# Layer A's causal mask: added to the scores by VectorE instead of multiplied in by TensorE

## The chip, the cores and the metric

The kernel runs on one core of a Trainium2 chip. The metric is the device time of one execution in microseconds (us); several executions are timed and their median is given. One further execution was taken by the hardware profiler, and every row below comes from that one.

The names of the profile are used throughout: PE is TensorE's matrix products, PEld its weight loads, DVE is VectorE, ACT is ScalarE, SP issues the weight transfers.

## What is computed

The program is four layers in a row on 256 tokens of width 1024, batch 1. The change lies in the first of them, a differential attention with 8 heads of two 64-wide components each:

```python
def block(args):
    i, qb1, qb2 = args
    qpos = i * QB + jnp.arange(QB)                 # QB = 128 queries
    mask = kpos[None, :] <= qpos[:, None]

    def probs(qb, k):
        s = jnp.einsum('bhqd,bshd->bhqs', qb, k).astype(jnp.float32) * scale
        return jax.nn.softmax(jnp.where(mask, s, -jnp.inf), axis=-1)

    a = probs(qb1, k1) - lam * probs(qb2, k2)
    return jnp.einsum('bhqs,bshe->bhqe', a.astype(v.dtype), v)
```

Of a head, the first 128 queries see keys 0 to 127 and the last 128 queries see keys 0 to 255. Only two 128x128 blocks for each component are cut by the diagonal: keys 0 to 127 for the first queries, and keys 128 to 255 for the last. The rest of the program (projections, a second attention, a recurrent layer, two wide feed-forward layers) is not touched.

## The kernel before

**Weights.** All weight matrices are streamed in 288 pieces of 128 rows by 1024 columns through four buffers `raw`. ScalarE rounds a piece to `w_hi` (`act_hi`, line 398), VectorE writes the remainder `w_lo` (`dve_lo`, line 411), and TensorE multiplies a piece in two banks, each with four products by `w_hi` and two by `w_lo` (all products go through the helper at line 433, all transposes through line 442). TensorE waits for `hi` of a piece before its first product and for `lo` before the fifth.

**Layer A.** Nothing is scheduled at run time: each engine has a written program (`pe_a`, `act_a`, `dve_a`), and runs it in that order. The first twelve pieces give queries and keys. Then a loop over ten steps runs the heads, one quarter of a projection before and after each head's work so that TensorE has products to do while a head's softmax is made. In step h, in this order:

- TensorE (`pe_a`): the scores of head h into one of two pairs of PSUM banks (`pe_a_scores`), the transposes of head h-2's mixed probabilities (`pe_a_mixed`), the value products of head h-4 (`pe_a_values`), then two projection quarters. In step 9 the transposes of the first features (`pe_a_features(0)`) come between.
- VectorE (`dve_a`): the mixing of head h-1 (`dve_a_mixed`, lines 1094 to 1103), the row maxima of head h (`dve_a_peak`, line 1084 twice, then line 1087), the output of head h-4 (line 1109), and `w_lo` of two pieces, with other steps between them.
- ScalarE (`act_a`): the copy of head h-2's transposed probabilities (line 1063), `w_hi` of a piece, the exponentials of head h (`act_a_probs`, line 1073 four times, each with its sum), `w_hi` of the next piece.

So a head goes round three engines: maxima on VectorE, exponentials on ScalarE, the split `w_hi` behind them on ScalarE, the split `w_lo` behind that on VectorE, the mixing, and then the maxima of the next head.

**The mask.** `pe_a_scores` opens each head's accumulation with two products (`mask_diagonal`, one for each component): a table of 0 and -1e30 times the identity, written to both diagonal blocks, over which the score products accumulate. The table `causal_r` is a rounded copy of a constant, made once by ScalarE at line 1208. The second attention has its own mask products with another table and keeps them.

Of the kernel before, what the change touches and what calls it, by code (L numbers as in the profile page):

```python
# [9 lines left out]
ALU = mybir.AluOpType  # L10
ACT = mybir.ActivationFunctionType
AX = mybir.AxisListType

P = 128
# [272 lines left out]
def build(nc, a, out):  # L287
    pe = Engine(nc, nc.tensor, "pe")
    act = Engine(nc, nc.scalar, "act")
    dve = Engine(nc, nc.vector, "dve")  # L290
# [22 lines left out]
    def over_scr(name, at, *shape):  # L313
        return nc.alloc_sbuf_tensor_at(name, [P, *shape], F32R, offset=scr_at + 4 * at)
# [18 lines left out]
    def c_(name, lo=0, hi=None):  # L333
        at, n = CONST[name]
        return const[:, at + lo:at + (n if hi is None else hi)]
# [5 lines left out]
    def view(buf, at, *dims):  # L341
        n = 1
        for d in dims:
            n *= d
        v = buf[:, at:at + n]
        if len(dims) == 1:
            return v
        names = "abcd"[:len(dims)]
        return v.rearrange(f"p ({' '.join(names)}) -> p {' '.join(names)}",
                           **{m: d for m, d in zip(names[1:], dims[1:])})  # L350
# [36 lines left out]
    def act_hi():  # L387

        i = act.turn
        act.turn += 1  # L390
        if i >= n_pieces:
            return
        act.q.wait_ge(arrived[i % RAW], 16 * (i // RAW + 1))
        if held_before[i] is not None:
            act.wait_ge(pe, "used", held_before[i])
        if i in feat_free:
            act.wait_ge(pe, *feat_free[i])
        act.q.activation(w_hi[slot[i]][:, :], raw[i % RAW][:, :], ACT.Copy).then_inc(act.done, act.mark("hi", i))  # L398
# [32 lines left out]
    def mm(o, lhs, rhs, start=True, stop=True, loose=False):  # L431
        kw = {"skip_group_check": True} if loose else {}
        return pe.q.matmul(o, lhs, rhs, start=start, stop=stop, **kw)  # L433
# [86 lines left out]
    def act_token_half(name, c, dst, pair, norm=None):  # L520
        act.wait_ge(pe, "half0", name, c)
        scale = 1.0
        if norm:
            act.wait_ge(act, "rstd", norm, 0)
            scale = norm_rstd[norm][0]
        act.q.activation(dst[:, 0], psum[:, 2 * pair, :], ACT.Copy, scale=scale).then_inc(
            act.done, act.mark("ev", name, c))
# [347 lines left out]
    mixed = [view(scr, 4352 + i * 384, 384) for i in range(2)]  # L875
    mixed_t = [view(scr, 5120 + i * 384, 384) for i in range(2)]
    rope = [view(scr, 5888 + i * 512, 4, ST, 8, ROT // 2) for i in range(2)]
    ident_r, causal_r = over_scr("ident_r", 6912, P), over_scr("causal_r", 7040, P)
    head_sq = [view(scr, 6 * P + i * 1024, ST, S) for i in range(2)]
    qk_sum, qk_rstd = tiny(4, ST, 8), tiny(4, ST, 8)  # L880
    turns = tiny(2, 4, ST, ROT // 2)
    qt, kt = feat[:, 0:8, :], feat[:, 8:16, :]
# [12 lines left out]
    def a_chunk(c):  # L895
        return proj[:, :, A_COLS[c] * NC:(A_COLS[c] + 1) * NC]
# [62 lines left out]
    def act_a_square(c):  # L959
        for step in evicted("A", c):  # L960
            act.wait_ge(*step)
        if c >= 2:
            act.wait_ge(dve, "A.qk_sum", c - 2)
        act.q.activation(qk_sq[c % 2], a_chunk(c), ACT.Square).then_inc(act.done, act.mark("A.qk_sq", c))

    def act_a_rstd(c):

        act.wait_ge(dve, "A.qk_sum", c)
        if c % 2:
            act_rstd(qk_sum[:, c], DA_DIM, qk_rstd[:, c], "A.qk", c)  # L970
        else:
            act_rstd(qk_sum[:, c], 1, qk_rstd[:, c], "A.qk", c, eps=eps64)

    def act_a_turned(c):
        act.wait_ge(pe, "A.turned", c)
        act.q.activation(a_feat(c)[:, :, 0:P], b4(A_TURN_BANK[c]), ACT.Copy, scale=qk_col[:, c % 2:c % 2 + 1]).then_inc(
            act.done, act.mark("A.qkT", c))
# [30 lines left out]
    def mask_diagonal(scores, unit, mask):  # L1008

        return mm(scores.rearrange("p (j n) -> p j n", n=P)[:, 0:3:2, :], unit[:, :],  # L1010
                  mask[:, :].unsqueeze(1).broadcast_to([P, 2, P]), True, False, True)

    def pe_a_scores(h):
        sc = sets[h % 2]
        for c in (0, 1) if h < 4 else (2, 3):
            pe.wait_ge(act, "A.qkT", c)
            pe.wait_ge(dve, "A.qkT", c)
        pe.wait_ge(act, "A.causal")
        if h >= 2:
            pe.wait_ge(act, "A.probs", h - 2)  # L1020
        for c in range(2):
            mask_diagonal(sc[:, c, 0:384], ident_r, causal_r)
        rows = [slice(64 * c, 64 * c + 64) for c in range(2)]
        for g in (0, 64):
            for c, r in enumerate(rows):
                mm(sc[g:g + 64, c, 0:P], qt[r, h, g:g + 64], kt[r, h, 0:P], False, False, True)
        for g in (0, 64):
            for c, r in enumerate(rows):
                last = mm(sc[g:g + 64, c, P:3 * P], qt[r, h, P + g:P + g + 64], kt[r, h, 0:S], False, True, True)
        last.then_inc(pe.done, pe.mark("A.scores", h))  # L1030
# [47 lines left out]
    def dve_a_peak(h):  # L1078
        z, sc, g = h % 2, sets[h % 2], 2 * (h % 4)
        dve.wait_ge(pe, "A.scores", h)  # L1080
        if h % 4 == 0:
            dve.wait_ge(act, "rstd", "A.qk", 2 * (h // 4))
        for t in range(ST):
            last = dve.q.tensor_reduce(peak[z][:, t, :], sc[:, :, tile_cols[t]], AX.X, ALU.max)
        last.then_inc(dve.done, dve.mark("A.max", h))
        dve.wait_ge(dve, "A.max", h)
        dve.q.scalar_tensor_tensor(peak[z], peak[z], -1.0, qk_rstd[:, 2 * (h // 4), :, g:g + 2], ALU.mult,
                                   ALU.mult).then_inc(dve.done, dve.mark("A.peak", h))
# [110 lines left out]
    def act_a():  # L1199
        act_hi()  # L1200
        act_token_half("A", 0, a_chunk(0), 0, "na")
        act_hi()
        act_a_square(0)
        act_hi()
        act_a_rstd(0)
        act.q.wait_ge(in_gain, 32)
        act.q.activation(ident_r[:, :], ident, ACT.Copy)
        act.q.activation(causal_r[:, :], c_("causal_neg"), ACT.Copy).then_inc(act.done, act.mark("A.causal"))
        act_hi()
        act_hi()  # L1210
        act_token_half("A", 1, a_chunk(1), 1, "na")
        act_hi()
        act_a_square(1)
        act_hi()
        act_a_rstd(1)
        act.wait_ge(dve, "A.lam_s")
        act.q.activation(lam_e, lam_s, ACT.Exp).then_inc(act.done, act.mark("A.lam_e"))
        act_hi()
        act.wait_ge(dve, "A.qk_col")
        act_a_turned(0)  # L1220
        act_hi()
        act_token_half("A", 2, a_chunk(2), 0, "na")
        act_a_quarter(0)
        act_a_turned(1)
        ya = [(u2_t, lambda k: sub_gain)]
        for step in range(DA_HEADS + 2):
            if step == 2:
                act_a_turned(2)
            if step == 9:
                act_feature("ya", 0, ya)  # L1230
                act_token_half("A", 7, a_chunk(7), 0, "na")
                act_a_pair_rstd(1)
            if step == 7:
                act.q.preload_act_table_set("silu_and_others")
            if 2 <= step:
                act_a_mixed(step - 2)
            if step == 0:
                act_a_square(2)
            if step == 2:
                act_a_square(3)  # L1240
            if step < 9:
                act_a_quarter(2 * step + 1)
            if step == 0:
                act_a_rstd(2)
            if step == 2:
                act_a_rstd(3)
            if step == 3:
                act_a_turned(3)
            if step < DA_HEADS:
                act_a_probs(step)  # L1250
            if step < 9:
                act_a_quarter(2 * step + 2)
            if step in (6, 8):
                act_a_pair_square(step // 2 - 3)
            elif step == 7:
                act_a_pair_rstd(0)
        act_hi()
        act_a_gate_end()
        act_feature("ya", 1, ya)
        act_hi()  # L1260
        act_a_pair_square(2)
        act.q.preload_act_table_set("natural_log_exp_and_others")
        act_hi()
        act_a_pair_rstd(2)
        act_hi()
        act_a_pair_square(3)
        act_hi()
        act_a_pair_rstd(3)
        act_feature("ya", 2, ya)
        act_feature("ya", 3, ya)  # L1270
        act_hi()
        act_hi()
        for _ in range(2):
            act_hi()
        for kk in range(2):
            act_feature("nb", kk, NB)
# [2644 lines left out]
```

## Time and profile before

| | |
|---|---|
| median of 3 timed executions | 948.66 us (948.6 to 948.98) |
| the profiled execution, its own time | 950.42 us |
| its span, first to last instruction | 948.7 us |
| TensorE's granted clock, mean | 0.999 of full speed |
| instructions | 17189 |

The span is what the profile's rows divide up; 1.7 us of the profiled execution's own time lie outside it. Busy time of an engine counts the instructions of its datapath only. A row in brackets such as [0.71 <-DVE small L1087] says how long the engine had been idle before the instruction, and what ended the idle time. Products are pipelined, so the time that a product takes from TensorE is the distance from its start to the next start, not its own duration.

### The profile page before, as it was taken

Reading aid. Unit: us, or ns where it says so; the run is one execution under the profiler, and the core shown is the slowest. Engines: PE = TensorE matmul, PEld = TensorE weight load, DVE = VectorE, ACT = ScalarE, POOL = GpSimd, SP = SyncE. Lnnn points to the kernel's source line nnn. Section 1 sums busy time; section 2 is a strip of 40 time slices with the busy share of each in tenths; the row PEclk is TensorE's granted clock in tenths of the full one; section 3 lists DMA queues with packets and bytes.
Section 4 is the critical chain, followed back from the end, with each engine's and each line's share of the span. In section 5 each row is a group of like instructions: output and inputs, shape, how many; then the busy total and the mean of one; then the engine's idle time right before and its main releaser. Section 6 shows DMA issues by size and latency. Waiting matters only on the chain.

```text
span 948.7 us, 17189 instructions
## 1 busy us (share of the span) xinstructions
PE 936.5 (99%) x6988; PEld 813.6 (86%) x6988; DVE 756.8 (80%) x1214; ACT 623.8 (66%) x1046; POOL 15.5 (2%) x28
## 2 busy tenths in 40 slices
PE   9999999999999999999999999999999999999997
PEld 7878789988889987889888888899888888888886
DVE  5787678555867998787999888877877779988885
ACT  6666767347766775577766666777456777666664
POOL 0000000000000000000000000004000000000000
PEclk9999999999999999999999999999999999999999
DMA  8734454743254444354676665645545637766651
GB/s 304 255 115 148 142 165 143 228 145 120 89 178 115 153 120 128 90 182 133 196 226 218 188 191 180 198 135 155 158 121 166 204 114 214 214 207 186 198 189 55
DMA packets 44654, 158.07 MB, mean 167 GB/s; under 512 B 4896, under 2 KB 6432, under 8 KB 44576
## 3 DMA queue, kind: packets, MB, share of 16 engines
q1 hardware_dynamic: 43568, 154.29, 52.5%
q0 software_dynamic: 576, 2.10, 0.6%
q8 instruction: 55, 0.90, 0.4%
q10 hardware_dynamic: 432, 0.59, 0.2%
q14 instruction: 23, 0.19, 0.1%
HBM read 155.91 MB, written 1.05 MB: 165 GB/s over the span
## 4 chain that ended last, share of the span: by engine, by line
PE 90%; ACT 4%; DVE 4%; DMA 1%; issue 0%; ACTq 0%; DVEq 0%
PE psum L433 88%; PE psum L442 2%; DVE w_lo L411 1%; ACT w_hi L398 1%; DMA raw<-in_pieces 1%; ACT scr L3158 0%; ACT normed L574 0%; DVE scr L3168 0%; DVE scr L3476 0%; ACT u_both L2980 0%; DVE scr L3150 0%; DVE scr L3144 0%; ACT L3268 0%; DVE feat L3470 0%; ACT scr L3453 0%
## 5 line engine op out<-in xcount | busy, mean ns | idle before, releaser
L411 DVE TENSOR_TENSOR w_lo<-raw,w_hi 128x1024 fp32r<-128x1024 f32 x241 | 290.9, 1219 | 43.1 <-ACT w_hi L398 42.6
L398 ACT ACTIVATE w_hi<-raw 128x1024 fp32r<-128x1024 f32 x241 | 249.8, 1052 | 41.7 <-PE psum L433 32.6
L433 PE MATMUL psum<-w_hi,u_hi 128*128 128x512 f32 x336 | 135.5, 404 | 0.6 <-ACT w_hi L784 0.3
L433 PE MATMUL psum<-w_hi,u_lo 128*128 128x512 f32 x336 | 130.9, 391 | 0.0
L433 PE MATMUL psum<-u_both,w_hi 128*128 128x512 f32 (+1 forms) x544 | 125.6, 378 | 0.0
L433 PEld LDWEIGHTS psum<-u_both,w_hi 128*128 128x128 f32 x544 | 97.6, 188 | 19.8 <-ACT w_hi L398 1.6
L433 PE MATMUL psum<-w_lo,u_hi 128*128 128x512 f32 x336 | 103.8, 390 | 0.0
L433 PE MATMUL psum<-u_hi,w_hi 128*128 128x256 f32 x320 | 81.7, 288 | 0.0
L433 PE MATMUL psum<-u_lo,w_hi 128*128 128x256 f32 x320 | 80.0, 283 | 0.0
L433 PEld LDWEIGHTS psum<-w_hi,u_hi 128*128 128x128 f32 x336 | 63.1, 188 | 15.4 <-issue 2.5
L3168 DVE SCALAR_TENSOR_TENSOR scr<-scr,cols 128x255 f32<-128x255 f32 (+1 forms) x176 | 73.5, 478 | 2.5 <-ACT scr L3158 2.3
L433 PE MATMUL psum<-u_both,w_early 128*128 128x256 f32 (+1 forms) x416 | 73.9, 325 | 1.3 <-ACT w_early L398 1.3
L433 PEld LDWEIGHTS psum<-w_lo,u_hi 128*128 128x128 f32 x336 | 63.0, 188 | 13.9 <-DVE w_lo L411 0.3
L3139 ACT ACTIVATE scr<-psum 128x512 f32<-128x512 f32 x44 | 26.0, 591 | 72.3 <-PE psum L433 72.1
L433 PEld LDWEIGHTS psum<-w_hi,u_lo 128*128 128x128 f32 x336 | 63.2, 188 | 11.7
L3158 ACT ACTIVATE scr<-scr,cols 128x256 f32<-128x256 f32 x88 | 48.2, 595 | 37.1 <-DVE scr L3150 37.1
L433 PEld LDWEIGHTS psum<-u_both,w_early 128*128 128x128 f32 x416 | 63.4, 189 | 9.8 <-ACT w_early L398 2.2
L433 PE MATMUL psum<-u_both,w_lo 128*128 128x256 f32 x512 | 68.2, 283 | 0.0
L433 PEld LDWEIGHTS psum<-u_both,w_lo 128*128 128x128 f32 x512 | 65.7, 191 | 1.8
L433 PEld LDWEIGHTS psum<-u_hi,w_hi 128*128 128x128 f32 x320 | 61.1, 191 | 1.1 <-issue 0.6
L433 PEld LDWEIGHTS psum<-u_lo,w_hi 128*128 128x128 f32 x320 | 61.2, 191 | 0.1
L411 DVE TENSOR_TENSOR w_early<-raw,w_early 128x1024 fp32r<-128x1024 f32 x46 | 56.0, 1218 | 0.7 <-ACT w_early L398 0.7
(338 smaller groups left out, 1593.4 us busy)
## 6 DMA issues: line engine op xcount, KB each, us to landing
raw<-in_pieces SPq DMA_DIRECT2D x287, 512.0 KB, 3.8
post_gain<-in_norm_gains POOLq DMA_DIRECT2D x4, 512.0 KB, 4.0
x_res<-in_x SPq DMA_DIRECT2D x4, 256.0 KB, 5.6
const<-in_table SPq DMA_DIRECT2D x1, 928.0 KB, 6.6
out_x<-x_res SPq DMA_DIRECT2D x1, 512.0 KB, 2.6
cols<-in_cols SPq DMA_DIRECT2D x1, 384.0 KB, 6.5
raw<-in_pieces ACTq DMA_DIRECT2D x1, 256.0 KB, 5.0
raw<-in_pieces SPq DMA_DIRECT2D x1, 256.0 KB, 4.7
```

What stands on the lines that cost most here:

```text
L398: act.q.activation(w_hi[slot[i]][:, :], raw[i % RAW][:, :], ACT.Copy).then_inc(act.done, act.mark("hi", i))
L411: dve.q.tensor_tensor(w_lo[slot[i]][:, :], raw[i % RAW][:, :], w_hi[slot[i]][:, :].bitcast(F32), ALU.subtract).then_inc(dve.done, dve.mark ...
L433: return pe.q.matmul(o, lhs, rhs, start=start, stop=stop, **kw)
L442: return pe.q.transpose(o, src, ident[0:n, 0:n])
L3139: act.q.activation(up_sum[j % 2], psum[:, bank:bank + 2, 0:S], ACT.Copy).then_inc(act.done, act.mark("up", l, j))
L3158: last = act.q.activation(conv[j % 2][:, i, :], up_sum[j % 2][:, i, :], ACT.Identity, scale=col(f"tap2_{l}", j + i * FT), bias=col(f"bias_ ...
L3168: dve.q.scalar_tensor_tensor(conv[j % 2][:, i, back:], up_sum[j % 2][:, i, 0:S - back], col(f"tap{tap}_{l}", j + i * FT), conv[j % 2][:, i ...
```

## The change

The two mask products of a head go, with the wait for their table and ScalarE's copy that made it. The first score product of each block now opens the accumulation. VectorE adds the constant table to both diagonal blocks of both components, in place in PSUM, with one instruction of 128x512 elements per head, and then waits for its own instruction before the row maxima.

```diff
@@ -875,7 +875,7 @@
-    ident_r, causal_r = over_scr("ident_r", 6912, P), over_scr("causal_r", 7040, P)
+    ident_r = over_scr("ident_r", 6912, P)
@@ -1015,15 +1015,12 @@
-        pe.wait_ge(act, "A.causal")
         if h >= 2:
             pe.wait_ge(act, "A.probs", h - 2)
-        for c in range(2):
-            mask_diagonal(sc[:, c, 0:384], ident_r, causal_r)
         rows = [slice(64 * c, 64 * c + 64) for c in range(2)]
         for g in (0, 64):
             for c, r in enumerate(rows):
-                mm(sc[g:g + 64, c, 0:P], qt[r, h, g:g + 64], kt[r, h, 0:P], False, False, True)
+                mm(sc[g:g + 64, c, 0:P], qt[r, h, g:g + 64], kt[r, h, 0:P], True, False, True)
@@ -1080,6 +1077,10 @@
         if h % 4 == 0:
             dve.wait_ge(act, "rstd", "A.qk", 2 * (h // 4))
+        diagonal = sc[:, :, 0:384].rearrange("p c (j n) -> p c j n", n=P)[:, :, 0:3:2, :]
+        dve.q.tensor_tensor(diagonal, diagonal, c_("causal_neg").unsqueeze(1).unsqueeze(1).broadcast_to([P, 2, 2, P]),
+                            ALU.add).then_inc(dve.done, dve.mark("A.masked", h))
+        dve.wait_ge(dve, "A.masked", h)
         for t in range(ST):
             last = dve.q.tensor_reduce(peak[z][:, t, :], sc[:, :, tile_cols[t]], AX.X, ALU.max)
@@ -1205,7 +1206,6 @@
         act.q.activation(ident_r[:, :], ident, ACT.Copy)
-        act.q.activation(causal_r[:, :], c_("causal_neg"), ACT.Copy).then_inc(act.done, act.mark("A.causal"))
```

On TensorE, at the scores of a head (here `feat` holds queries and keys, `causal_r` the mask table and `ident_r` the identity), the difference reads, - for before and + for now:

```order
 L433 MATMUL psum<-w_hi,u_lo 128x512
 L433 MATMUL psum<-w_lo,u_hi 128x512 x2
-L433 MATMUL psum<-causal_r,ident_r 128x2x128 x2
 L433 MATMUL psum<-feat 64x128 x4
 L433 MATMUL psum<-feat 64x256 x4
```

The score products now stand directly behind the last `w_lo` products of the quarter ahead of them.

On VectorE, at the maxima of head 0, between the split of a piece and the sums of squares (line 986):

```order
 L411 TENSOR_TENSOR w_lo<-raw,w_hi 128x1024
 L981 TENSOR_SCALAR feat<-psum,par 128x4x128
-L1084 TENSOR_REDUCE small<-psum 128x2 x2
-L1087 SCALAR_TENSOR_TENSOR small<-small 128x4
+L1081 TENSOR_TENSOR psum<-psum,const 128x4x128
+L1085 TENSOR_REDUCE small<-psum 128x2 x2
+L1088 SCALAR_TENSOR_TENSOR small<-small 128x4
 L986 TENSOR_REDUCE small<-scr 128x16
 L411 TENSOR_TENSOR w_lo<-raw,w_hi 128x1024
```

One instruction came in ahead of the maxima; the others kept their order, under line numbers one higher. On ScalarE one copy is gone, and the exponentials' line 1073 is now 1070.

## Rows read from the trace of the kernel before

**Rows 1.** The page, part 1: busy us (share of the span), instructions, by engine.

```profile
PE 936.5 (99%) x6988; PEld 813.6 (86%) x6988; DVE 756.8 (80%) x1214; ACT 623.8 (66%) x1046; POOL 15.5 (2%) x28
```

**Rows 2.** Busy time in three stretches of the head loop: stretch, length, engines, clock, DMA.

```profile
60.40:75.50 15.10, 15.10 (x102) 12.01 (x100) 14.55 (x29) 11.07 (x28) 0.00 (x0) 1.00 0.40 135
75.50:98.70 23.20, 23.20 (x160) 18.67 (x158) 16.54 (x33) 15.91 (x38) 0.00 (x0) 1.00 0.52 155
98.70:113.50 14.80, 14.80 (x93) 12.38 (x93) 9.96 (x21) 10.84 (x21) 0.00 (x0) 1.00 0.41 116
```

**Rows 3.** Timeline of TensorE at head 0: start us, us, instruction (equal neighbours merged).

```profile
45.72 0.61 PE L433 MATMUL psum<-w_lo,u_hi 128*128 128x512 f32 x2
46.17 0.40 PE L433 MATMUL psum<-causal_r,ident_r 128*128 128x256 f32 x2
46.50 0.88 PE L433 MATMUL psum<-feat 64*64 64x128 f32 x16
```

**Rows 4.** Timeline of TensorE in a later layer, `w_lo` products directly before 64-wide ones.

```profile
352.75 0.62 PE L433 MATMUL psum<-w_lo,u_hi 128*128 128x512 f32 x2
353.30 0.51 PE L433 MATMUL psum<-scr 64*64 64x64 f32 x19
```

**Rows 5.** VectorE's groups by line and shape: busy us, mean ns, idle before.

```profile
L715 DVE TENSOR_TENSOR x_res<-psum,x_res 128x512 f32<-128x512 f32 x8 | 5.3, 685 | 2.7 <-PE psum L433 2.7
L993 DVE TENSOR_TENSOR big<-big,small 128x1024 f32<-128x1024 f32 x2 | 2.4, 1222 | 0.0
```

**Rows 6.** Timeline of VectorE at the maxima of head 0.

```profile
47.45 1.02 DVE L1084 TENSOR_REDUCE small<-psum 128x2 f32<-128x256 f32 x2 [2.14 <-PE psum L433]
48.50 0.16 DVE L1087 SCALAR_TENSOR_TENSOR small<-small 128x4 f32<-128x4 f32 x1
48.58 1.21 DVE L986 TENSOR_REDUCE small<-scr 128x16 f32<-128x1024 f32 x1
```

**Rows 7.** Timeline of VectorE: heads 2 and 3, and the stretch of head 7's mixing.

```profile
60.66 0.75 DVE L981 TENSOR_SCALAR feat<-psum,par 128x512 f32<-128x512 f32 x1 [1.71 <-PE psum L442]
61.33 1.22 DVE L411 TENSOR_TENSOR w_lo<-raw,w_hi 128x1024 fp32r<-128x1024 f32 x1
...
72.88 0.16 DVE L1087 SCALAR_TENSOR_TENSOR small<-small 128x4 f32<-128x4 f32 x1
...
108.53 1.23 DVE L411 TENSOR_TENSOR w_lo<-raw,w_hi 128x1024 fp32r<-128x1024 f32 x1 [3.65 <-ACT w_hi L398]
...
112.27 0.69 DVE L1144 TENSOR_TENSOR normed<-normed,small 128x512 f32<-128x512 f32 x1
112.87 1.22 DVE L411 TENSOR_TENSOR w_lo<-raw,w_hi 128x1024 fp32r<-128x1024 f32 x1
```

**Rows 8.** Timeline of ScalarE: first exponentials of heads 1, 3, 4, 6, and two splits.

```profile
56.86 0.46 ACT L1073 ACTIVATE scr<-psum,small 128x128 f32<-128x128 f32 x1 [0.46 <-DVE small L1087]
...
58.83 1.07 ACT L398 ACTIVATE w_hi<-raw 128x1024 fp32r<-128x1024 f32 x1
...
73.44 0.45 ACT L1073 ACTIVATE scr<-psum,small 128x128 f32<-128x128 f32 x1
...
80.00 0.46 ACT L1073 ACTIVATE scr<-psum,small 128x128 f32<-128x128 f32 x1 [0.71 <-DVE small L1087]
...
94.48 0.45 ACT L1073 ACTIVATE scr<-psum,small 128x128 f32<-128x128 f32 x1
...
100.79 0.49 ACT L1063 ACTIVATE scr<-psum 128x384 f32<-128x384 f32 x1 [1.47 <-PE psum L433]
...
103.47 0.69 ACT L921 ACTIVATE big<-psum,small 128x512 f32<-128x512 f32 x1 [0.66 <-PE psum L433]
...
107.44 1.06 ACT L398 ACTIVATE w_hi<-raw 128x1024 fp32r<-128x1024 f32 x1
```

**Rows 9.** Timeline of TensorE at the end of the head loop.

```profile
110.66 0.62 PE L433 MATMUL psum<-w_lo,u_hi 128*128 128x512 f32 x2
...
113.47 0.60 PE L442 MATMUL psum<-first,normed 128*128 128x128 f32 x4
```

## The prediction

> **What bounds the kernel now.** I read the page's busy shares first. TensorE is busy 99% of the span, VectorE 80%, ScalarE 66% [rows 1]; whatever lets TensorE start the next product earlier shortens the program, unless it then has to wait for somebody. So the second view is busy time by stage, over the stretch in which the change lies: from 60.40 to 113.50 us TensorE has not one gap, at full granted clock, while VectorE is busy 14.55 of 15.10 us in the part around heads 2 and 3, and much less behind it [rows 2]. The reader is to see two things there: TensorE is the bound, and VectorE, which is to get the work, is for 15 us nearly as full. The third view is the timelines of the three engines, to find how late VectorE and ScalarE may come before TensorE stands still. That decides the sum.
>
> **What TensorE is relieved of.** At head 0 the last two `w_lo` products start at 45.72, the mask products at 46.17 and the scores at 46.50 [rows 3]. From the `w_lo` products to the scores it is 0.78 us. Without the masks it is not 0.45: where such a pair stands directly before 64-wide products, as the scores are, the distance is 0.55 (352.75 to 353.30) [rows 4], so a tenth of a microsecond belongs to the change of shape and stays. The saving is 0.78 - 0.55 = 0.23 us per head, 8 x 0.235 = 1.88 us for all. The bounds are 0.23 and 0.33, the distance from masks to scores, which would be 2.6 us. I take 0.235, since rows 4 have the very neighbours that the changed program has. Head 2's masks stand behind transposes, and I count them alike. The scores' own products cost what they did; that the first one opens the accumulation adds none.
>
> **What ScalarE is relieved of.** One copy of 128x128 in the early pieces, and one wait of TensorE for it. It made nobody wait, and I count it at nothing; its cover is the lead of the splits over TensorE. No DMA and no step of any queue moves.
>
> **What VectorE gets.** Per head one addition of 128x512 elements, in place in PSUM, and a wait for its own end. No row of the trace has VectorE writing to PSUM. The nearest is the addition of a PSUM bank to x, 128x512: 685 ns [rows 5]. Its lower bound is what follows below for an instruction without a wait, 0.60; its upper bound is 1.22 us, the row of twice as many elements, as if reading and writing the same memory took a pass each. I take 0.69, the nearest row. The wait: the row maxima of head 0 start at 47.45, take 1.02 together, and line 1087, which waits for them, starts at 48.50, 0.03 us after their end; the next instruction, which waits for nothing, starts 0.08 us later, while line 1087 is still in its 0.16 us [rows 6]. So a wait shows the instruction's whole length plus 0.03, and the addition costs the chain 0.72 us per head (bounds 0.60 and 1.25).
>
> The Trainium skill speaks against that price: "VectorE: DVE Perf Modes", section "The DRAIN you can't avoid", has an instruction start only when the pipe of the one before has emptied, with or without a semaphore, so that the semaphore costs nothing extra. The trace differs: line 1087, which waits, starts 0.03 us behind the end of the instruction before it, and line 986, which does not, 0.08 us ahead of that end [rows 6]. By that rule an addition would cost the chain 0.60 us, which is the first rival below. On writing to PSUM the Trainium skill's page "PSUM — Partial Sum Buffer", section "Specifications (TRN2)", gives VectorE 1.04 ns per element where elements are not sent in pairs, an estimate of 512 x 1.04 = 0.53 us of streaming in one pass, by which the addition is no longer than the forecast takes it; no row here shows such a write.
>
> **Where it lies.** In time VectorE has room for 8 x 0.72 = 5.8 us. But the maxima stand on a ring: maxima of a head, its exponentials on ScalarE, the split behind them on ScalarE, the split behind that on VectorE, the mixing, the next head's maxima. Queued behind the new wait on VectorE are the maxima and all the splits `w_lo` behind them; ScalarE waits for the maxima, with the splits `w_hi` queued behind its exponentials; TensorE waits for both splits. I follow the ring, in absolute times:
>
> Head 0: VectorE idled 2.14 us for TensorE's scores [rows 6], which now come 0.23 earlier; the addition puts the maxima at -0.23 + 0.72 = +0.49. Head 1: everything between is a chain of waits, so +0.49 + 0.72 = +1.21. ScalarE indeed waited for line 1087 there (56.86, 0.46 us idle), and its split at 58.83 moves to 60.04 and ends at 61.11 [rows 8]. VectorE idled 1.71 us at 60.66 for transposes of TensorE [rows 7] and makes up most of its delay; its split at 61.33, which needs ScalarE's, starts at 61.14, or -0.19. From there it ran almost without a pause [rows 2], so two more additions count in full: line 1087 of head 3 ended at 72.88 + 0.16 = 73.04 [rows 7], now 73.04 - 0.19 + 1.44 = 74.29, and head 3's exponentials start at 74.33 instead of 73.44 [rows 8]. Head 4's started at 80.00, when line 1087 let them: a lap of the ring of 6.56 us, now 7.28. Two more laps bring head 6 to 74.33 + 3 x 7.28 = 96.17 instead of 94.48 [rows 8]. From there to the split at 107.44 ScalarE took 12.96 us, with 1.47 and 0.66 idle for TensorE [rows 8]. TensorE is earlier now and ScalarE later, so both idle times vanish: 96.17 + 10.83 = 107.00, or -0.44.
>
> TensorE by then would be at -1.88. VectorE's split that waits for this one (108.53, 3.65 us idle before it [rows 7]) ends at 109.76 - 0.44; its products start at 110.66 [rows 9], 0.90 behind, so TensorE can gain at most 0.44 + 0.90 = 1.34. On VectorE's queue line 1144 follows without a pause and ends at 112.27 + 0.69 = 112.96 [rows 7]; the transposes of its result start at 113.47 [rows 9], 0.51 behind. With 0.03 for the handing over, TensorE can gain 0.44 + 0.51 - 0.03 = 0.92. **Of 1.88 us saved, 0.92 remain**, and TensorE has a new gap or two, 1 us together, between 109 and 113 us. Behind it VectorE and ScalarE wait for TensorE again, and the rest of the program follows with this shift. The profiled execution would go from 950.42 (span 948.7) to about 949.5 (span 947.8); the median of the timed runs stands 1.76 below the profiled one, and 948.66 - 0.92 gives 947.7.
>
> With a for the addition's cost, seven additions lie on the ring before the place that decides: gain = 0.92 - 7 x (a - 0.72), at most 1.88. It is 1.88 at 0.58 and nothing at 0.85.
>
> **Rivals.** First, the wait is free. Instructions of 128x512 without one start 0.60 us apart (112.27 to 112.87 [rows 7]). With a = 0.60 the gain is 0.92 + 0.84 = 1.76: 946.9. For it: the ring is read from one execution, and slack that I missed has the same effect. Against it: rows 6. Chance 0.20. Second, the gain is eaten: a near 0.85, or one engine's idle time that I counted as vanishing stays; the result is 948.66 within half a microsecond. Chance 0.15. Third, slower: writing back into the PSUM bank that is read takes a second pass, a = 1.25. Then the ring's lap is 6.56 + 1.25 = 7.81 us and the sum is -0.92 + 7 x 0.53 = +2.8: 951.5. It is slower from a = 0.85 on. For it: no row shows such a write. Against: every 128x512 row with PSUM on one side reads alike. Chance 0.09. Fourth, the masks cost their whole 0.33 and the ring has room: -2.6, 946.1. Rows 4 speak against the first half, the ring against the second. Chance 0.04. My forecast keeps 0.52.
>
> **The numbers.** The likeliest is 947.7. The range 946.7 to 949.3 holds the forecast, the free wait and the eaten gain, 0.87 together; the slower rival and the whole saving stay outside. A measurement of this kernel can tell some 0.2%, 1.9 us, from no change, and the whole saving on TensorE is just that. So faster by more is the fourth rival and the tip of the first, 0.05; slower by more is the third where a is over 1.12, 0.06; within it 0.89.
>
> **What would show it.** Right: the sixteen mask products gone; the scores 0.55 us behind the `w_lo` products; the addition's row at 0.69 us with the maxima 0.72 behind its start; ScalarE's idle times for TensorE in heads 3 to 7 gone; exponentials of head 6 near 96.2; a gap of TensorE near 110 to 113 us released by `w_lo` and by line 1144 (now 1145). Wrong: an addition of a microsecond or more; no gap there and a span shorter by 1.9 us; or a gap earlier, at heads 3 to 6, which would mean that a split's lead was less than I read.

## The result, and the profile after

| | before | after |
|---|---|---|
| median of the executions timed side by side | 949.18 us | 950.54 us (950.29 to 951.29) |
| ratio after / before, 95% interval | | 1.0015 [1.0008, 1.0021] |
| the profiled execution, its own time | 950.42 us | 950.29 us |
| its span | 948.7 us | 948.9 us |
| TensorE's granted clock | 0.999 | 0.999 |
| instructions | 17189 | 17164 |

The changed kernel is slower, by 1.36 us between the medians. The forecast was a gain of 0.92 us and a range up to 949.3.

The page of after, part 1 (busy us, share of the span, instructions), beside [rows 1]:

```profile
PE 935.4 (99%) x6972; PEld 810.3 (85%) x6972; DVE 761.7 (80%) x1222; ACT 623.9 (66%) x1045; POOL 15.5 (2%) x28
```

TensorE lost sixteen products and is busy 1.1 us less, VectorE gained eight instructions and is busy 4.9 us more. Nothing of this says that the program got longer. The stretches of [rows 2] do. Columns: stretch, length, busy us and instructions of PE, PEld, DVE, ACT and POOL, clock, DMA share, GB/s.

```profile
60.40:75.50 15.10, 13.81 (x95) 10.39 (x92) 14.06 (x29) 10.11 (x23) 0.00 (x0) 1.00 0.49 140
75.50:98.70 23.20, 23.03 (x150) 17.87 (x151) 19.19 (x37) 15.24 (x40) 0.00 (x0) 1.00 0.47 136
98.70:113.50 14.80, 14.80 (x88) 11.95 (x87) 10.65 (x21) 13.27 (x25) 0.00 (x0) 1.00 0.45 136
```

In the first stretch TensorE was busy 15.10 of 15.10 us before; now 13.81. In the last, where the prediction put the gap, it is busy throughout. So the loss is early (a first stop, at 58.5, lies even ahead of these stretches), and the list of TensorE's waits in the whole span of after names it (columns: engine and line that waited, what ended the wait: us in all, times, longest):

```profile
PE psum L433 <- DVE big L533: 2.2, 2, 1.3
...
PE psum L433 <- DVE big L1110: 1.2, 1, 1.2
```

The second row was there before, under line 1109. The first is new: two waits for line 533. That line is no split. It is the read-out of a finished projection chunk: VectorE copies the chunk's second PSUM bank, scaled, to SBUF (`dve_token_half`), and TensorE may not start the next chunk in that bank until this has been done. The timeline of TensorE in after, from head 0's scores to the second wait (start us, us, instruction, idle time and what ended it):

```profile
45.48 0.61 PE L433 MATMUL psum<-w_lo,u_hi 128*128 128x512 f32 x2
46.03 0.88 PE L433 MATMUL psum<-feat 64*64 64x128 f32 x16
...
57.07 0.61 PE L433 MATMUL psum<-w_lo,u_hi 128*128 128x512 f32 x2
58.53 0.50 PE L433 MATMUL psum<-w_hi,u_hi 128*128 128x512 f32 x1 [0.85 <-DVE big L533]
58.87 0.39 PE L433 MATMUL psum<-w_hi,u_lo 128*128 128x512 f32 x1
...
75.67 0.51 PE L433 MATMUL psum<-w_hi,u_hi 128*128 128x512 f32 x1 [1.33 <-DVE big L533]
76.01 0.39 PE L433 MATMUL psum<-w_hi,u_lo 128*128 128x512 f32 x1
```

The reader is to see that both stops come at the first product of a bank. VectorE's queue at those two places, in after:

```profile
55.87 0.69 DVE L1081 TENSOR_TENSOR psum<-psum,const 128x512 f32<-128x512 f32 x1
56.60 1.02 DVE L1085 TENSOR_REDUCE small<-psum 128x2 f32<-128x256 f32 x2
57.65 0.16 DVE L1088 SCALAR_TENSOR_TENSOR small<-small 128x4 f32<-128x4 f32 x1
57.73 0.74 DVE L533 TENSOR_SCALAR big<-psum,small 128x512 f32<-128x512 f32 x1
...
73.00 0.69 DVE L1081 TENSOR_TENSOR psum<-psum,const 128x512 f32<-128x512 f32 x1
73.73 1.02 DVE L1085 TENSOR_REDUCE small<-psum 128x2 f32<-128x256 f32 x2
...
74.87 0.74 DVE L533 TENSOR_SCALAR big<-psum,small 128x512 f32<-128x512 f32 x1
```

Addition, maxima, line 1088, read-out: the read-out stands behind the maxima, in heads 1 and 3, and so behind the new addition and its wait. It ends at 58.47 and at 75.61, and TensorE starts 0.06 us later both times. Before, the same two read-outs on VectorE:

```profile
57.07 0.75 DVE L533 TENSOR_SCALAR big<-psum,small 128x512 f32<-128x512 f32 x1 [0.25 <-PE psum L433]
...
72.97 0.74 DVE L533 TENSOR_SCALAR big<-psum,small 128x512 f32<-128x512 f32 x1
```

and the products that needed them, on TensorE:

```profile
58.23 0.39 PE L433 MATMUL psum<-w_hi,u_hi 128*128 128x512 f32 x1
...
74.04 0.39 PE L433 MATMUL psum<-w_hi,u_hi 128*128 128x512 f32 x1
```

They ended at 57.82 and 73.71, and TensorE started at 58.23 and 74.04. The leads were 0.41 and 0.33 us, less than one addition. They leave no trace in a view of waits, since nobody waited.

How far TensorE stands from before, at the same instruction (starts in us; the shifts are taken from unrounded times):

| instruction at, before | after | shift |
|---|---|---|
| first projection product, 8.49 | 8.24 | -0.25 |
| scores of head 0, 46.50 | 46.03 | -0.47 |
| 53.20, ahead of the first stop | 52.50 | -0.70 |
| 58.45, the product behind the first stop | 58.87 | +0.41 |
| 67.81 | 67.93 | +0.13 |
| 74.27, the product behind the second stop | 76.01 | +1.74 |
| 98.66 | 99.65 | +0.98 |
| 132.12, end of layer A | 133.43 | +1.31 |

The first row is an accident of the two profiled executions: nothing is changed ahead of it. From there to the end of the layer the shift grows by 1.56 us. Of this -1.86 are the eight heads' mask products, 0.23 at the scores of each. The rest, 3.4 us, is lost: 1.11 at the first stop, 1.61 at the second, 0.19 at 61.6, 0.13 at 90.6, where the next read-out is late, and 0.38 at the last transposes of the layer, which stand at 132.55 (131.37 before). No trace shows what caused this last piece: VectorE's line 1145, whose result those transposes need, started 0.47 us behind the end of the instruction ahead of it, against 0.11 in before. Of the kernels below only the one that adds the mask twice has it too, so it need not belong to the change.

The two spans differ by only 0.2 us. The traced execution of before lost about 1 us between 655 and 720 us, in a later layer: at 664.8, 686.9 and 697.0 the shift of after falls by 0.29, 0.26 and 0.46, and that of the kernel without masks (below) falls by as much at the same places. TensorE was busy 77.88 us in before from 640 to 720, against 78.51 in after. The medians do not contain that: the shift grew by 1.56 over the layer, or 1.18 without the last 0.38, and the medians differ by 1.36.

### The profile page after: what moved, and what is told of

Same layout as the page of the kernel before. It is cut to its first block, busy times and chain, and to the rows that moved or that the text cites. A ratio compares the mean times of both kernels' runs of the same rounds, so it can differ in the third digit from the quotient of the medians.

```text
span 948.9 us, 17164 instructions
## 1 busy us (share of the span) xinstructions
PE 935.4 (99%) x6972; PEld 810.3 (85%) x6972; DVE 761.7 (80%) x1222; ACT 623.9 (66%) x1045; POOL 15.5 (2%) x28
## 4 chain that ended last, share of the span: by engine, by line
PE 88%; DVE 6%; ACT 5%; DMA 0%; issue 0%; ACTq 0%; DVEq 0%
PE psum L433 85%; PE psum L442 2%; DVE w_lo L411 1%; ACT w_hi L398 1%; DMA raw<-in_pieces 0%; ACT scr L3158 0%; ACT normed L574 0%; DVE small L1085 0%; DVE scr L3168 0%; DVE scr L3476 0%; ACT u_both L2980 0%; DVE scr L3150 0%; DVE scr L3144 0%; DVE psum L1081 0%; ACT L3268 0%
```

## The experiments

All ratios are to the kernel before on the same chip, with 95% intervals.

**Theories.** One: the two read-outs behind the addition cost more than the masks gave. Rival: the ring of the prediction is slower than read, and the splits behind it hold TensorE. A second rival: an addition in PSUM disturbs TensorE by itself.

### The read-outs moved to ScalarE

After, with the second bank of chunks 3, 4 and 5 read out by ScalarE right behind the first. VectorE keeps the addition.

```diff
-        return [(act, "ev", "A", c)] if c == 6 else evicted("A", c)
+        return [(act, "ev", "A", c)] if 3 <= c <= 6 else evicted("A", c)
...
-                act_token_half("A", c, a_chunk(c), 0, "na")
+                for b in range(2):
+                    act.wait_ge(pe, f"half{b}", "A", c)
+                    act.q.activation(a_chunk(c)[:, b], psum[:, b, :], ACT.Copy, scale=norm_rstd["na"][b]).then_inc(
...
-        if n % 4 == 3 and n < 12:
-            dve_token_half("A", 3 + n // 4, a_chunk(3 + n // 4), 0, "na")
```

> The changed kernel, with the second bank of projection chunks 3, 4 and 5 read out of PSUM by ScalarE (behind the first bank, which it reads already) instead of by VectorE behind the row maxima; VectorE keeps the mask's addition. Theory (the time went into TensorE waiting for VectorE's read-outs, which stand behind the addition): the gaps near 58.5 and 75.7 us are gone, 1.1 and 1.6 us come back, and the ring of the prediction is what is left: 0.9 to 1.4 us faster than before (ratio 0.9985 to 0.999). Rival (the splits or the ring itself took it, the read-outs are only where it shows): the waits come back elsewhere before 100 us, and the time stays 1 to 1.5 us above before (1.001 to 1.0015).

Measured: 949.25 beside 949.35 us, 0.9997 [0.9988, 1.0006]. TensorE at the two places, and where it stops now:

```profile
57.54 0.39 PE L433 MATMUL psum<-w_hi,u_hi 128*128 128x512 f32 x1
...
61.56 0.52 PE L442 MATMUL psum<-first,scr 128*128 128x128 f32 x3 [0.81 <-ACT feat L977]
...
73.73 0.39 PE L433 MATMUL psum<-w_hi,u_hi 128*128 128x512 f32 x1
...
103.08 0.47 PE L433 MATMUL psum<-w_hi,u_hi 128*128 128x512 f32 x1 [0.89 <-ACT big L921]
```

Both stops are gone with the additions still in place: the slowdown of the change goes with them. But the 1.88 us do not come out: the time is 0.1 us below before, where 0.9 to 1.4 were expected. ScalarE's own read-outs are late now: line 977, the features, behind a late split, and line 921, the gates of chunk 6, behind two copies and splits. So the rival has a part: the ring does hold TensorE, by other read-outs.

The same move without the addition, in the kernel before, is the control:

> The kernel before (masks on TensorE), with the second bank of projection chunks 3, 4 and 5 read out by ScalarE instead of VectorE: the control of the first experiment's other half. Theory: before, those read-outs were ready 0.3 to 0.4 us ahead of TensorE, so moving them gains nothing: 0.9997 to 1.0003. Rival (the move is a gain in its own right, and the first experiment's return came from that): 0.5 us faster or more.

Measured: 949.38 beside 949.26 us, 1.0002 [0.9993, 1.0011]. The move by itself gives and costs nothing that can be measured.

### What TensorE's half is worth

After without the addition; layer A's causal mask is left out.

```diff
-        diagonal = sc[:, :, 0:384].rearrange("p c (j n) -> p c j n", n=P)[:, :, 0:3:2, :]
-        dve.q.tensor_tensor(diagonal, diagonal, c_("causal_neg").unsqueeze(1).unsqueeze(1).broadcast_to([P, 2, 2, P]),
-                            ALU.add).then_inc(dve.done, dve.mark("A.masked", h))
-        dve.wait_ge(dve, "A.masked", h)
```

> The changed kernel without the addition: no mask at all, neither on TensorE nor on VectorE (what it leaves out is the causal mask of layer A). It measures TensorE's saving alone. Theory: 8 x 0.235 = 1.9 us saved, less 0.2 to 0.4 at the read-out of chunk 4, whose lead over TensorE was only 0.33 us: 1.5 to 1.7 us faster than before (0.9982 to 0.9984). Rival (the saving of a head is smaller than worked out, or the score products that open the accumulation cost something): under 1 us, and the scores start more than 0.33 us behind the last w_lo product.

Measured: 947.52 beside 949.35 us, 0.9981 [0.9972, 0.999]. That is 1.83 us, a little more than expected. In its trace the shift goes from -0.30 at 8 us to -1.85 at 98.66: of the saving, 0.2 went at 60.8 and 0.15 at 74. A faster TensorE uses up the leads by itself.

### What VectorE's half costs

Before, with those four lines added, so that the mask is added twice and TensorE keeps its products.

> The kernel before, with its mask products on TensorE, and the addition on VectorE besides (the masked entries get it twice). It measures the addition's harm alone. Theory: TensorE waits 0.9 us at the read-out of chunk 3 and 1.2 us at that of chunk 4, with a little at chunk 5: 2.1 to 2.6 us slower than before (1.0022 to 1.0027). Rival (the ring of the prediction alone, seven additions less the slack): 0.9 to 1.0 us slower, with TensorE's waits between 107 and 115 us.

Measured: 951.92 beside 949.35 us, 1.003 [1.0018, 1.0041], or 2.57 us. TensorE in that trace:

```profile
58.36 0.50 PE L433 MATMUL psum<-w_hi,u_hi 128*128 128x512 f32 x1 [0.62 <-DVE big L533]
...
75.49 0.51 PE L433 MATMUL psum<-w_hi,u_hi 128*128 128x512 f32 x1 [1.02 <-DVE big L533]
```

The same two stops come from the addition alone, shorter because TensorE comes later. The two halves by themselves, -1.83 and +2.57, make +0.74, against +1.36 for the change. That difference is within the noise of the three ratios, but the traces show it at the two stops: they put TensorE back by 0.89 and 1.30 us here, by 1.11 and 1.61 in after. The halves do not add up, since the saving lengthens the same waits.

### Which heads: late or early

The mask on VectorE for heads 4 to 7 alone, behind both read-outs that stopped TensorE (that of chunk 5 is still to come); heads 0 to 3 keep the products.

```diff
-        for c in range(2):
-            mask_diagonal(sc[:, c, 0:384], ident_r, causal_r)
+        if h < 4:
+            for c in range(2):
+                mask_diagonal(sc[:, c, 0:384], ident_r, causal_r)
...
+        if h >= 4:
+            diagonal = sc[:, :, 0:384].rearrange("p c (j n) -> p c j n", n=P)[:, :, 0:3:2, :]
```

> Heads 0 to 3 keep the mask products on TensorE, heads 4 to 7 get the addition on VectorE. Theory (the harm is done at heads 1 and 3, where VectorE is full and a read-out follows the maxima): 4 x 0.235 = 0.94 saved, 0.2 to 0.4 lost at the read-out of chunk 5: 0.5 to 0.8 us faster than before (0.9992 to 0.9995). Rival (each addition costs about the same wherever it stands, 3.3 us over eight heads): half of the change's loss, 0.7 us slower.

Measured: 948.7 beside 949.35 us, 0.9994 [0.9985, 1.0003]. At the read-out of chunk 5, at 88.66, TensorE falls back by 0.30 us, as expected. The opposite, heads 0 to 3 on VectorE:

> The reverse: heads 0 to 3 get the addition on VectorE, heads 4 to 7 keep the mask products, the read-outs stay where they were. Theory (the harm is done at heads 1 and 3): the changed kernel's trace up to head 4 carries over, 1.9 to 2.3 us slower than before (1.002 to 1.0024), more than the change itself. Rival (every addition costs alike): 0.7 us slower.

Measured: 951.04 beside 949.26 us, 1.0021 [1.0012, 1.003]. The waits of TensorE in that trace, from 40 to 135 us:

```profile
PE psum L433 <- DVE big L533: 2.2, 2, 1.3
PE psum L433 <- DVE big L1115: 1.2, 1, 1.2
PE psum L433 <- DVE u_lo L659: 0.2, 1, 0.2
```

The early half has the whole loss and more, +1.78 us, somewhat less than was expected; the late half, with the same additions, is 0.65 us below before, though its interval holds 1. That falls in with the first theory. An addition that disturbed TensorE wherever it stands would have shown in both.

Late heads with the read-outs on ScalarE as well:

> Heads 4 to 7 get the addition on VectorE, heads 0 to 3 keep the mask products, and ScalarE reads out the second bank of chunks 3, 4 and 5. Theory: 4 x 0.235 = 0.94 saved, the 0.2 to 0.4 lost at chunk 5's read-out comes back, and the ring of maxima and exponentials, late by 0.8 us at head 6 only, reaches chunk 6's read-out just in time: 0.8 to 1.0 us faster than before (0.999). Rival (the ring binds as soon as it carries any addition): 0.5 us faster or less, with a wait of TensorE for the gates' read-out near 102 us.

Measured: 948.5 beside 949.26 us, 0.9993 [0.9984, 1.0001]: 0.76 us, a little under what was expected. One stop for line 921 is left, at 102.21: 0.12 us of idle time, and TensorE is 0.37 later behind it.

### The next limit

Heads 2 to 7 on VectorE, read-outs on ScalarE:

> Heads 2 to 7 get the addition on VectorE, heads 0 and 1 keep the mask products, and ScalarE reads out the second bank of chunks 3, 4 and 5. It asks what is left of the gain in the first experiment. Theory (the ring decides: head 3's maxima come 1.4 us late, and that lateness stays up to the read-out of chunk 6's gates, on ScalarE behind head 6's exponentials): TensorE waits there until about 103.3 us whatever it saved before, and the time is within 0.3 us of before (0.9997 to 1.0003), like the first experiment's. Rival (the 0.8 us wait of the first experiment near 61 us is a loss of its own): 0.6 to 0.9 us faster than before.

Measured: 949.41 beside 949.26 us, 1.0001 [0.9992, 1.001]. TensorE:

```profile
103.51 0.47 PE L433 MATMUL psum<-w_hi,u_hi 128*128 128x512 f32 x1 [1.15 <-ACT big L921]
```

The gates of chunk 6 cost what the two more heads had brought, and more. They are read out on ScalarE behind the late exponentials. So three kernels read out their first bank earlier, in step 7, ahead of head 5's copy and a split:

```diff
-                act_a_gates(c)
+                act_a_gates(c, (1,))
...
                 act.q.preload_act_table_set("silu_and_others")
+                act_a_gates(6, (0,))
```

With all heads on VectorE, then with heads 4 to 7, then with heads 2 to 7:

> The first experiment's kernel (all eight additions on VectorE, chunks 3 to 5 read out by ScalarE), with one more step moved: in step 7 ScalarE reads out the first bank of chunk 6 (line 921) ahead of the copy of head 5's transposes and of a split, instead of behind them. Theory (what was left in the first experiment is TensorE's 0.8 us for the feature read-out near 61.5 us and 0.9 us for this read-out near 103 us): the wait near 103 us is gone, the split at 107.0 us and line 1144's transposes then leave 0.9 us of the saving, as the prediction had it: 0.8 to 1.0 us faster than before (0.999). Rival (the ring holds TensorE by other waits all the same): as the first experiment, within 0.3 us of before.

> Additions on VectorE for heads 4 to 7 only, chunks 3 to 5 read out by ScalarE, and the first bank of chunk 6 read out first in step 7. Theory: no wait of TensorE is left that was not there before, and the whole saving of four heads shows: 0.9 us faster than before (0.999), up to 0.3 us faster than the sixth experiment. Rival (a wait elsewhere takes its place): as the sixth, 0.7 us faster or less.

> Additions on VectorE for heads 2 to 7, mask products for heads 0 and 1, chunks 3 to 5 read out by ScalarE, the first bank of chunk 6 read out first in step 7. It asks for the last step of the prediction: 6 x 0.235 = 1.41 us are saved and the waits near 61 and 103 us are gone, so TensorE should now run into the splits and line 1144's transposes between 108 and 114 us. Theory (the prediction's leads there, 0.90 and 0.51 us behind a split at 107.0, hold): TensorE waits 0.4 to 0.6 us there, and 0.8 to 1.0 us of the saving remain (0.999). Rival (those leads were misread): no wait there, 1.3 us faster than before (0.9986).

Measured: 948.29 beside 949.4 us, 0.999 [0.9981, 0.9999]; 948.46 beside 949.4 us, 0.999 [0.9981, 0.9999]; 948.5 beside 949.36 us, 0.9992 [0.9983, 1.0001]. TensorE's waits of the first, all heads, from 40 to 135 us:

```profile
PE psum L433 <- DVE big L1111: 1.2, 1, 1.2
PE psum L442 <- ACT feat L977: 0.8, 1, 0.8
PE psum L433 <- DVE u_lo L659: 0.2, 1, 0.2
```

and of the second, heads 4 to 7:

```profile
PE psum L433 <- DVE big L1116: 1.2, 1, 1.2
PE psum L433 <- DVE u_lo L659: 0.2, 1, 0.2
```

The gap for line 921 is out of both lists. Only the feature read-out is left in the first, and nothing new in the second. But a stop for line 921 remains that is too short for the lists. TensorE at the product that needs the second bank of these gates, in the first and in the second kernel:

```profile
103.48 0.50 PE L433 MATMUL psum<-w_hi,u_hi 128*128 128x512 f32 x1
...
103.67 0.50 PE L433 MATMUL psum<-w_hi,u_hi 128*128 128x512 f32 x1
```

Line 921 ended there at 103.43 and 103.62, and TensorE falls back by 0.32 and 0.24 us against before. The first expected the split at 107.0 and line 1144's transposes to hold the rest; they did not: it lost 0.90 at 61.44 and these 0.32. The second expected no new wait. Both times are below before by about a thousandth (after stands at 1.0015), with intervals that end just below 1. The four kernels between 948.29 and 948.5 cannot be told apart. For heads 2 to 7 a gap of 0.4 to 0.6 near 108 to 114 us was expected, and did not come: TensorE there, in that kernel,

```profile
103.62 0.50 PE L433 MATMUL psum<-w_hi,u_hi 128*128 128x512 f32 x1 [0.18 <-ACT big L921]
...
112.59 0.60 PE L442 MATMUL psum<-first,normed 128*128 128x128 f32 x4
```

starts the transposes at 112.59 with no wait, behind VectorE's

```profile
111.68 0.68 DVE L1151 TENSOR_TENSOR normed<-normed,small 128x512 f32<-128x512 f32 x1
```

which ended at 112.36. Its time is as expected, but for another reason than expected: the time went at 103.62, where ScalarE read out the gates' second bank behind a split, and where TensorE falls back by 0.46 us, counted with the slower start behind the stop.

## Why the prediction was wrong, point by point

**The saving on TensorE: right for seven heads.** From the `w_lo` products to the scores it is now 45.48 to 46.03, 0.55 us, as taken from [rows 4]; before it was 0.78 [rows 3]. The Trainium skill, "TensorEngine Tiling (Array Packing)", section "Key Properties", has the array drain when the tile mode changes; the row agrees, at 0.10 us more than between products of one shape (0.45).

Head 2, which the prediction counted alike, saved almost nothing. Its scores stand between the transposes of queries and keys (`first,big`) and those of head 0's mixed probabilities (`first,scr`), and the latter wait until ScalarE and VectorE have read out the former. Head 2's scores and the second transposes on TensorE, in before and in after, and VectorE's read-out in after:

```profile
60.79 0.88 PE L433 MATMUL psum<-feat 64*64 64x128 f32 x16
61.60 0.55 PE L442 MATMUL psum<-first,scr 128*128 128x128 f32 x3
...
60.99 0.88 PE L433 MATMUL psum<-feat 64*64 64x128 f32 x16
61.99 0.52 PE L442 MATMUL psum<-first,scr 128*128 128x128 f32 x3
...
61.10 0.75 DVE L981 TENSOR_SCALAR feat<-psum,par 128x512 f32<-128x512 f32 x1 [1.49 <-PE psum L442]
```

From the scores to the transposes it was 0.81 us and is now 1.00, with the read-out ending at 61.85, 0.14 ahead of them (0.15 in the kernel without masks). The same 0.19 to 0.20 is lost in the kernel without masks and in both with heads 2 to 7 on VectorE: the mask products had filled that wait.

**The addition's price: right.** The group of the addition in after (us in all, mean ns, idle before):

```profile
L1081 DVE TENSOR_TENSOR psum<-psum,const 128x512 f32<-128x512 f32 x8 | 5.5, 693 | 1.9 <-PE psum L433 1.9
```

693 ns against 0.69 taken, and 55.87 to 56.60, 0.73 us, to the maxima against 0.72. The rival of a free wait falls with this, and so does the second pass in PSUM: it was the one rival of a slower program, but the slower program came by another way.

**The ring: right as far as it could be seen.** In the kernel with the read-outs moved, whose trace runs 0.23 us early from the start, head 6's exponentials and the split behind them, on ScalarE:

```profile
96.06 0.46 ACT L1071 ACTIVATE scr<-psum,small 128x128 f32<-128x128 f32 x1 [2.49 <-DVE small L1089]
...
106.80 1.06 ACT L398 ACTIVATE w_hi<-raw 128x1024 fp32r<-128x1024 f32 x1
```

The prediction had 96.17 and 107.00. In after itself they are at 96.93 and 108.42, late because TensorE had stopped; the laps of the ring from head 3 to head 6, 7.31 us each (74.99, 82.30, 89.61, 96.93), are as forecast (7.28).

**Who waits: wrong, and this step decided.** The prediction listed what is queued behind the new wait on VectorE as "the maxima and all the splits `w_lo` behind them", and let TensorE wait "for both splits" alone. The read-outs of chunks 3 and 4 are queued there too, between the maxima and the split, and TensorE waits for them. The prediction's own numbers would have found it. It had head 1 at +1.21 at the exponentials, with TensorE at -0.47 or more; a read-out with 0.25 us of idle time ahead of it and a lead of 0.41 cannot follow: 1.21 - 0.25 + 0.47 - 0.41 = 1.02 us of waiting. The first stop put the product of the new bank back by 1.0 (from -0.70 to +0.30). The prediction also named a gap at heads 3 to 6 as a sign that a split's lead was misread; the gaps came at heads 1 and 3, and no split made them. The same was missed on ScalarE, where the exponentials have a feature read-out and the gates of chunk 6 behind them: they hold the program at 61.56 and 103.08 once VectorE's read-outs are out of the way.

**The limit of 0.92 near 110 to 113 us: not reached in any kernel.** In after, TensorE has no gap there, since it had lost more earlier. The nearest is the kernel with heads 2 to 7 above: line 1151 ended at 112.36, and the transposes came 0.23 behind. The prediction had that line ending at 112.96 - 0.44 = 112.52. In the kernel with the read-outs moved, with all eight additions on the ring, it ended at 112.31, in an execution that starts 0.23 earlier. So VectorE reaches that line when the prediction says, but TensorE had lost its gain before, and no run shows the limit bind.

**The range.** It was built from prices of the addition (0.60 to 1.25) and one place for the end of the ring. The error lay in neither. It had no case for a consumer that was left out: the 3.4 us lost in after are read-outs, but for the 0.38 at its end, and the sum held none of them.

## What to carry to other kernels

Before an instruction is put into an engine's queue, go through every instruction queued behind it up to the next idle time, and read for each who waits for it and with what lead: PSUM read-outs that free a bank for TensorE come first, since their leads (0.41 and 0.33 us here) show in no list of waits. That the engine has room in total, 5.8 us here, says nothing about it. A saving on the engine that bounds the kernel shortens all those leads by as much again, so the two halves of such a trade cannot be priced apart and added.

## What the runs showed of the hardware

A stop of TensorE costs more than the wait. Behind the first stop the product at 58.53 is followed by the next at 58.87, 0.34 us on, where such a pair otherwise stands 0.22 to 0.23 apart; behind the second it is 75.67 to 76.01, 0.34 again. So a stop adds 0.11 us of its own. In the kernel with heads 4 to 7 and all read-outs in their place it is the same: 88.66 to 89.00. The first pair behind a head's scores, where nobody waits, is as far apart (53.31 to 53.65 in after), so the wait as such need not be the cause; no run shows what is.

The idle time in the lists is less than a stop costs by a further 0.16 us, since the product before it counts as busy for its 0.39 us, while the next one would start 0.23 behind it. Idle times of 0.62, 0.85, 1.02 and 1.33 us put TensorE back by 0.89, 1.11, 1.30 and 1.61, and the stops of 0.24 to 0.32 us above are in no list at all. To price a stop, compare the starts of the same products in two traces.

VectorE writes over the PSUM bank that it reads at no extra price: 693 ns for 128x512, against 685 for the addition of a PSUM bank into SBUF [rows 5].
